# Hybrid decoder step on eight cores: the low parts of all weights made by VectorE, three of them no longer by GpSimd, and the page scores spread further into the key stage

## The chip, the cores and the metric

The kernel runs as one program on the 8 cores of one Trainium2 chip; cores 0 to 3 are on one die, 4 to 7 on the other. The time is device microseconds of the slowest core. The cores don't talk to each other: each gets its inputs ahead and returns its share.

## The reference, cut to what matters

One layer of a decoder in which two groups of heads work side by side on the same normalised input: differential attention (4 heads, softmax of two key maps, the second subtracted with a learned weight) and gated linear attention (GLA, 4 heads, a state per head with a decay that depends on the data). There is a prompt of 1024 tokens with 16 meta tokens ahead, and a sample batch of 8 requests of 4 tokens with 4096 cached positions each, in 32 pages of 128.

```python
hn = rms_norm(h, norm_w)
dq, dk, dv, dg, gq, gk, gv, gg, ga = split(hn @ w_in)      # D = 1024
dq, dk = rms_norm(dq, q_norm_w), rms_norm(dk, k_norm_w)
lg = log_sigmoid(ga @ gla_wa2 + gla_ba) / 16               # decay, rank 16
# group A: a = softmax(q k^T * scale + rel_bias, causal);  o = (a[0] - lam * a[1]) @ v
#          sample: keys and values are 32 cached pages, found by page_table, and the 4 new ones
# group B: S' = exp(b_last) S + sum_s k exp(b_last - b_s) v;  o = q exp(b) S + chunk part
mix = concat(rms_norm(o_d) * (1 - lam_init) * silu(dg), rms_norm(o_g) * silu(gg))
y = h + mix @ w_out
```

All is float32. Besides y the new key and value rows and the final GLA states are returned.

## The kernel before

Each core takes 128 tokens of the prompt and one sample request as its own 132 columns. It works out keys, values and GLA sums for all tokens by itself (9 tiles of tokens: `NT` = 9).

**Three matmuls for one.** To keep the accuracy of float32 with the fast float32r matmul, each operand is split into a high part (rounded to float32r) and a low part (the rest). A product is high x high, low x high and high x low. The weights come as blocks of 256 columns, each in two halves of 512 KB (`raw`, a ring of `NRAW` = 4 halves). ScalarE makes the high part of a half (`split_hi`, L1279, tiles wh), VectorE the low part (`split_lo`, L1587, tiles wl), except the second halves of blocks 3, 4 and 5, which stand in `POOL_LO` and are made by GpSimd (L724) between page gathers. SP orders the load of a half as soon as the low part of the half four places before it is made (`load_w`). `wait_split` holds TensorE until both parts of the half it wants are there.

**Stages.** (1) 9 tiles of tokens are turned, weighed and multiplied by block 0; logits and suffix sums of the decay (`logits`, `suffix`, `add_u`) run between. (2) The own stage: 18 units (`own(n)`, n = 0 to 17), two for each of blocks 1 to 9 (q, dg, gq, gg, gv), each 16 matmuls on the core's own columns (L749, L750). In unit n the second half of block 3 is wanted by n = 4, that of block 4 by n = 6, that of block 5 by n = 8. Each unit is summed by VectorE (L1818), which frees one of three banks. After the units of gv a `state_before` of 24 matmuls follows. (3) The key stage: 18 units (`key_unit(n)`), 9 for each of two key blocks, each 24 matmuls (L743 to L745; the short tile of 20 rows at L755 to L758). ScalarE squares the result (ksq, L1470), VectorE sums it (kss, L1970), ScalarE takes the root, VectorE normalises (kn, L1976), TensorE turns it one unit later (`turn_keys`, L1005) and ScalarE copies it out (kt). (4) The value stage with the softmax of the prompt, then (5) the output projection.

**The decode part hides in stages 2 and 3.** GpSimd gathers the 32 key pages and then the 32 value pages into a ring of `PR` = 7 slots (L714), a gather as soon as the page 7 places before it is used. `score_page(p)` (L966) runs after own unit n or key unit n, by the lists `PAGE_COUNTS` (first list: own units 8 to 17, second: key units from 0). Four pages make a group; its scores lie in bank `group_bank(g)` = (3, 4, 3, 4, 3, 5, 6, 7)[g]. ScalarE copies a full group out (`scores_out`, srow), TensorE turns it (`turn_scores`, L973), and ScalarE copies the turned scores to es (`turned_scores_out`, L1384, semaphore `es_out`). The first page of a group waits where its bank was used before:

```python
if x == 0:
    if group_bank(g) in [group_bank(b) for b in range(g)]:
        pe.wait_ge(es_out, 1 + max(b for b in range(g) if group_bank(b) == group_bank(g)))
```

A group that is full after own unit n is turned after own unit n + 2 if there is one, the last of the own stage after key unit 0; one that is full after key unit n is turned after key unit n + 1. In the key unit, turning comes ahead of the unit's page scores. `turned_scores_out` is the last thing but one that ScalarE does for a unit. When all groups are out: `score_new`, `decode_max` (VectorE, L1924), its transpose (after unit `MXT_AFTER`), the spread (in unit `MXB_IN`), `less_max` (L1934), the exponential (ScalarE, one unit on), `decode_sums` (L1939), the sum over rows (TensorE L1124, after unit `LSB_AFTER`), `decode_weights`. `add_values` (L1101) uses the value pages by `VALUES_AFTER`.

**GLA inside the key stage.** `sample_products` and `chunk_products(heads)` (L1054) follow the units of `A_AFTER`; VectorE masks their results at the start of its next unit (`chunk_masks`, L1882 and L1886), and the products of heads 2 and 3 wait for the masks of heads 0 and 1 (`a_out`).

Engines work their queues in order. Line numbers are those of the profile.

Of the kernel before, what the change touches and what calls it, by code (L numbers as in the profile page):

```python
# [17 lines left out]
F32 = mybir.dt.float32  # L18
# [14 lines left out]
NB, TS = 8, 4  # L33
# [23 lines left out]
GSTACK = 32 + 16  # L57
# [63 lines left out]
def hymba_core(nc):  # L121
# [105 lines left out]
    wa2_lo = a1.take("wa2_lo", [17, CB], F32R)  # L227
# [100 lines left out]
    whi_done, wlo_done, wlo_pool = sem("whi_done"), sem("wlo_done"), sem("wlo_pool")  # L328
# [95 lines left out]
    POOL_LO = [(w, 1) for w in range(3, 6)]  # L424

    def wait_lo(eng, g):

        by_pool = sum(1 for w, x in POOL_LO if 2 * w + x <= g)
        eng.wait_ge(wlo_done, g + 1 - by_pool)
        if by_pool:  # L430
            eng.wait_ge(wlo_pool, by_pool)
# [87 lines left out]
    PAGE_COUNTS = (2, 2, 2, 2, 2, 1, 1, 2, 2, 2), (4, 4, 3, 3)  # L519
# [22 lines left out]
    A_AFTER = {6: (0, 1), 8: (2, 3)}  # L542
    OG_AFTER, ST_AFTER, GSS_AFTER = 10, 12, 14

    NEW_IN, MXT_AFTER, MXB_IN, LSB_AFTER = 6, 6, 7, 9
    VALUES_AFTER = {n: range((n - 8) * NPAGES // (NKV - 8), (n - 7) * NPAGES // (NKV - 8)) for n in range(8, NKV)}
# [45 lines left out]
    def _(sp):  # L592
# [38 lines left out]
        load_x(1)  # L631
        sp.dma_start(tab[:], tab_d).then_inc(table_in, 16)
        sp.dma_start(c4, c4_d).then_inc(table_in, 16)
        load_x(2)
        sp.dma_start(wa2b[:], wa2_d).then_inc(gate_in, 16)
# [63 lines left out]
    def _(pool):  # L699
# [3 lines left out]
        pool.tensor_tensor(wa2_lo[:], wa2b[0:17, :], wa2_hi[0:17, :].bitcast(F32), ALU.subtract).then_inc(gate_in, 1)  # L703
# [16 lines left out]
        for p in range(NPAGES):  # L720
            if p % 2 == 0 and 1 <= p // 2 <= len(POOL_LO):
                w, x = POOL_LO[p // 2 - 1]
                pool.wait_ge(whi_done, 2 * w + x + 1)
                pool.tensor_tensor(half(1, w, x), raw_half(w, x), half(0, w, x).bitcast(F32), ALU.subtract)\  # L724
                    .then_inc(wlo_pool, 1)
# [14 lines left out]
    def _(pe):  # L740
# [68 lines left out]
        def logits(g, suffixes):  # L809
# [10 lines left out]
            pe.matmul(bank[0:r, 7, 0:CB], ga_t[0:17, g % 2, 0:r], wa2_lo[:], start=False, stop=True).then_inc(logit_done, 1)  # L820
# [194 lines left out]

        def key_unit(n):
# [7 lines left out]
            for k in range(KT):  # L1024
# [5 lines left out]
                if k == HK - 1 and n == NEW_IN:  # L1030
                    score_new()
                if k == HK - 1 and n == MXB_IN:
# [4 lines left out]

        def sample_products():

            pe.wait_ge(factor_done, 1)  # L1040
            pe.wait_ge(es_out, NG)
            for hh in range(H):
# [62 lines left out]
        for n in range(NKV):  # L1105
# [7 lines left out]
            if n == 5:  # L1113
                sample_products()
# [459 lines left out]
    def _(dve):  # L1574
# [8 lines left out]
        def split_lo(w, x):  # L1583
            if (w, x) in POOL_LO:
                return
# [656 lines left out]
```

## Time and profile before

| | |
|---|---|
| runs | 332.72, 334.2, 357.5 us; median 334.2 us |
| profiled execution | 334.21 us, of which the span of the slowest core (5) is 332.1 us |
| spans of cores 0 to 7 | 322.5, 325.9, 323.8, 320.3, 328.0, 332.1, 326.9, 329.4 us |
| busy on core 5: matmuls, VectorE, ScalarE, GpSimd | 309.0, 192.2, 157.4, 86.5 us |
| DMA over the span | 147 GB/s |

The profile is of the slowest core. On core 5 the own stage lies at about 88 to 143 us, the key stage at 143 to 237 us, the value stage at 237 to 295 us. "PE" is TensorE, "DVE" VectorE, "ACT" ScalarE, "POOL" GpSimd, "SP" the engine that orders most transfers.

### The profile page before, as it was taken

How to read it: one execution, taken by the hardware profiler on the slowest of the kernel's cores; microseconds unless marked ns; L12 is line 12 of the kernel's file. 1: busy time of each engine (PE TensorE's matmuls, PEld its weight loads, DVE VectorE, ACT ScalarE, POOL GpSimd, SP SyncE). 2: the span in 40 equal slices, each digit the busy share in tenths (PEclk: the TensorE clock that was granted, in tenths of full speed). 3: DMA queues.
4: the chain of work that ended last, by engine and by line, in shares of the span. 5: the costliest groups of instructions: out<-in, count | busy, mean ns of one | idle time of the engine just before them, and what ended most of it. 6: DMA issues, size and time to landing. Idle time of an engine off the chain costs nothing.

```text
span 332.1 us, 6749 instructions; the slowest of 8 cores (320.3 to 332.1 us)
## 1 busy us (share of the span) xinstructions
PE 309.0 (93%) x2681; PEld 272.9 (82%) x2681; DVE 192.2 (58%) x422; ACT 157.4 (47%) x334; POOL 86.5 (26%) x82
## 2 busy tenths in 40 slices
PE   8897999999988899997889999999998999999996
PEld 8676899897877789985679789787776888999996
DVE  3578899875687776654437752152547435452464
ACT  2777766734486355552433343224542434446330
POOL 0220022120259754656510363563000000000000
PEclk9999999999999799999999998999999999999999
DMA  7987979121458999965560353667000001442202
GB/s 205 266 287 173 200 245 227 37 67 57 120 178 253 278 306 311 318 207 182 154 225 0 90 147 104 187 153 291 2 2 5 2 0 62 162 128 63 67 0 67
DMA packets 17731, 48.40 MB, mean 146 GB/s; under 512 B 3176, under 2 KB 6592, under 8 KB 17700
## 3 DMA queue, kind: packets, MB, share of 16 engines
q1 hardware_dynamic: 12580, 31.18, 32.4%
q0 software_dynamic: 5120, 16.78, 16.6%
q8 instruction: 22, 0.36, 0.5%
q14 instruction: 9, 0.07, 0.1%
HBM read 46.54 MB, written 2.20 MB: 147 GB/s over the span
## 4 chain that ended last, share of the span: by engine, by line
PE 58%; DVE 18%; ACT 9%; issue 4%; POOL 4%; another core or an unknown queue 3%; DMA 3%; SPq 0%; DVEq 0%; ACTq 0%
PE bank L743 8%; PE bank L745 7%; PE bank L744 7%; PE bank L749 6%; PE bank L750 6%; PE bank L1207 3%; DMA xraw<-x 3%; PE bank L774 2%; POOL wl L724 2%; PE bank L1167 2%; PE bank L781 2%; PE bank L777 2%; POOL page L714 2%; ACT e L1508 2%
## 5 line engine op out<-in xcount | busy, mean ns | idle before, releaser
L743 PE MATMUL bank<-wh,xt_s 128*128 128x256 f32 x256 | 76.2, 298 | 0.0
L745 PE MATMUL bank<-wl,xt_s 128*128 128x256 f32 x256 | 72.9, 285 | 0.6 <-issue 0.6
L744 PE MATMUL bank<-wh,xt_s 128*128 128x256 f32 x256 | 72.8, 284 | 0.0
L743 PEld LDWEIGHTS bank<-wh,xt_s 128*128 128x128 f32 x256 | 49.0, 192 | 4.3 <-issue 3.6
L745 PEld LDWEIGHTS bank<-wl,xt_s 128*128 128x128 f32 x256 | 49.2, 192 | 0.8 <-issue 0.8
L744 PEld LDWEIGHTS bank<-wh,xt_s 128*128 128x128 f32 x256 | 49.2, 192 | 0.0
L1587 DVE TENSOR_TENSOR wl<-raw,wh 128x1024 fp32r<-128x1024 f32 (+1 forms) x27 | 34.1, 1266 | 19.2 <-ACT wh L1279 13.6
L714 POOL DMA_INDIRECT page<-kpool,idx x32 | 34.9, 1091 | 34.7 <-PE bank L856 14.7
L749 PE MATMUL bank<-xt_s,wh 128*128 128x264 f32 x144 | 38.9, 304 | 4.2 <-POOL wl L724 3.9
L714 POOL DMA_INDIRECT page<-vpool,idx x32 | 31.7, 989 | 41.2 <-PE bank L1101 32.4
L750 PE MATMUL bank<-xt_s,wl 128*128 128x264 f32 x144 | 36.8, 290 | 0.0
L1279 ACT ACTIVATE wh<-raw 128x1024 fp32r<-128x1024 f32 (+1 forms) x30 | 31.4, 1053 | 7.8 <-DMA raw<-w 6.1
L749 PEld LDWEIGHTS bank<-xt_s,wh 128*128 128x128 f32 x144 | 28.0, 194 | 7.1 <-issue 4.8
L750 PEld LDWEIGHTS bank<-xt_s,wl 128*128 128x128 f32 x144 | 28.0, 195 | 0.1
L1470 ACT ACTIVATE ksq<-bank 128x256 f32<-128x256 f32 (+1 forms) x18 | 6.9, 381 | 41.0 <-PE bank L745 27.6
L1970 DVE TENSOR_REDUCE kst<-ksq 128x4 f32<-128x256 f32 (+1 forms) x18 | 7.5, 418 | 30.4 <-ACT ksq L1470 29.9
L711 POOL CAST xnh<-xraw 128x1024 fp32r<-128x1024 f32 (+1 forms) x8 | 10.2, 1270 | 49.8 <-PE bank L745 44.8
L1548 ACT ACTIVATE vt<-bank,rs 128x256 f32<-128x256 f32 (+1 forms) x18 | 8.5, 472 | 29.5 <-PE bank L745 27.8
L743 PE MATMUL bank<-kh,xnh 128*128 128x256 f32 x56 | 16.1, 287 | 0.0
L1976 DVE TENSOR_TENSOR kn<-bank,kst 128x256 f32<-128x256 f32 (+1 forms) x18 | 7.6, 423 | 14.2 <-ACT kst L1476 8.7
L744 PE MATMUL bank<-kh,xnl 128*128 128x256 f32 x56 | 15.7, 281 | 0.0
L745 PE MATMUL bank<-kl,xnh 128*128 128x256 f32 x56 | 15.7, 280 | 0.0
(346 smaller groups left out, 671.2 us busy)
## 6 DMA issues: line engine op xcount, KB each, us to landing
raw<-w SPq DMA_DIRECT2D x34, 512.0 KB
xraw<-x SPq DMA_DIRECT2D x8, 512.0 KB, 10.2
xr<-xf SPq DMA_DIRECT2D x6, 512.0 KB, 11.2
raw<-w SPq DMA_DIRECT2D x2, 544.0 KB
skew_d<-band_d SPq DMA_DIRECT2D x4, 192.0 KB
xres<-xt SPq DMA_DIRECT2D x1, 528.0 KB, 3.5
yt<-ys SPq DMA_DIRECT2D x4, 132.0 KB
bias<-skew_d SPq DMA_DIRECT2D x2, 256.0 KB, 4.9
```

The costliest lines, as they stand in the source:

```text
L711: pool.tensor_copy(xnh[0:r, n % 3, :], xraw[0:r, visit(j) % NX, :]).then_inc(xn_hi, 1)
L714: pool.indirect_dma_start(page[:, n % PR, :], None, pool_d, bass.IndirectOffsetOnAxis(ap=idx[:, p:p + 1], axis=0)).then_inc(page_in[n % PR ...
L743: pe.matmul(out, ah, bh, start=start, stop=False)
L744: pe.matmul(out, al, bh, start=False, stop=False)
L745: return pe.matmul(out, ah, bl, start=False, stop=stop)
L749: pe.matmul(out, weights(0, w)[:, k, c], moving, start=start, stop=False)
L750: return pe.matmul(out, weights(1, w)[:, k, c], moving, start=False, stop=stop)
L1207: ins = pe.matmul(head_out(h), vt[0:r, i, h * DV:(h + 1) * DV], pt[0:r, PT_SLOT[h], x, :], start=(x == 0), stop=(x == NT - 1))
L1279: act.activation(half(0, w, x), raw_half(w, x), ACT.Copy).then_inc(whi_done, 1)
L1548: act.activation(vt[0:r, i, b * CB:(b + 1) * CB], v_bank(n)[0:r, :], ACT.Copy, scale=rs[0:r, KV_R, i:i + 1])\
L1587: dve.tensor_tensor(half(1, w, x), raw_half(w, x), half(0, w, x).bitcast(F32), ALU.subtract)\
L1976: dve.tensor_tensor(g4(kn[0:r, n % 3, :]), g4(bank[0:r, n % 2, 0:CB]), kst[0:r, n % 2, 2, :].unsqueeze(2).to_broadcast([r, 4, DK]), ALU.mu ...
```

## The change

- `POOL_LO` goes, and with it `wlo_pool`: VectorE makes the low parts (3,1), (4,1) and (5,1) too, in their place in its queue.
- `PAGE_COUNTS`: own units 8 to 17 score 14 pages (1, 1, 1, 1, 1, 1, 2, 2, 2, 2) and not 18, key units 0 to 5 score 3 each, and not units 0 to 3 (4, 4, 3, 3). So groups 0, 1, 2 are full after own units 11, 14, 16, group 3 after key unit 0, and so on.
- `A_AFTER`, `NEW_IN`, `MXT_AFTER`, `MXB_IN`, `LSB_AFTER` and `VALUES_AFTER` move by one unit, apart from the chunk products of heads 2, 3, which stay after unit 8. The sample products move from after unit 5 to the middle of unit 7.
- The second logit matmul reads 96 rows and not 17 (rows 48 on are zero in both parts of wa2), and the input wa2b has 96 rows and is loaded ahead of tab, c4 and x(2).

```diff
--- before.py
+++ after.py
@@ -54,7 +54,7 @@
 STACK = 32 + EXT
 DEEP = 64 + EXT
 WARM = (18, 6)
-GSTACK = 32 + 16
+GSTACK = 96
 XAT = [KT * sum(XWIDE[:n]) for n in range(NT)]
 NEAR = P + EXT + P
 FAR = TOK - NEAR
@@ -224,7 +224,7 @@
     ga_t = a1.take("ga_t", [GSTACK, 2, P], F32R)
     wa2b = a1.take("wa2b", [GSTACK, CB])
     wa2_hi = a1.take("wa2_hi", [GSTACK, CB], F32R)
-    wa2_lo = a1.take("wa2_lo", [17, CB], F32R)
+    wa2_lo = a1.take("wa2_lo", [GSTACK, CB], F32R)
     labs = a1.take("labs", [P, 2, CB])
     lg_ring = a1.take("lg_ring", [P, 2, CB])
     lgsum = a1.take("lgsum", [P, CB])
@@ -325,7 +325,7 @@
     diag_r, rb_done, rb_out, xo_done, own_hi, own_lo, kv_scales = (
         sem(n) for n in ("diag_r", "rb_done", "rb_out", "xo_done", "own_hi", "own_lo", "kv_scales"))
     xhi_done, xlo_done, xn_hi, xn_done = sem("xhi_done"), sem("xlo_done"), sem("xn_hi"), sem("xn_done")
-    whi_done, wlo_done, wlo_pool = sem("whi_done"), sem("wlo_done"), sem("wlo_pool")
+    whi_done, wlo_done = sem("whi_done"), sem("wlo_done")
     zg_done, zs_done = sem("zg_done"), sem("zs_done")
     ga_done, ga_out, logit_done = sem("ga_done"), sem("ga_out"), sem("logit_done")
     l1p_done, lg_done, lgsum_done = sem("l1p_done"), sem("lg_done"), sem("lgsum_done")
@@ -421,14 +421,9 @@
         at = x * NRAW * HK * CB // 2 if w == 0 else raw_at(w, x)[0] * HK * CB
         return raw[:, at:at + HK * width(w)]
 
-    POOL_LO = [(w, 1) for w in range(3, 6)]
-
     def wait_lo(eng, g):
 
-        by_pool = sum(1 for w, x in POOL_LO if 2 * w + x <= g)
-        eng.wait_ge(wlo_done, g + 1 - by_pool)
-        if by_pool:
-            eng.wait_ge(wlo_pool, by_pool)
+        eng.wait_ge(wlo_done, g + 1)
 
     def wait_split(pe, w, x=1):
 
@@ -516,7 +511,7 @@
 
 
     PAGES_FROM = 8
-    PAGE_COUNTS = (2, 2, 2, 2, 2, 1, 1, 2, 2, 2), (4, 4, 3, 3)
+    PAGE_COUNTS = (1, 1, 1, 1, 1, 1, 2, 2, 2, 2), (3, 3, 3, 3, 3, 3)
     upto = [sum((PAGE_COUNTS[0] + PAGE_COUNTS[1])[:n]) for n in range(len(PAGE_COUNTS[0] + PAGE_COUNTS[1]) + 1)]
     assert upto[-1] == NPAGES
     PAGES_IN_OWN = {n: range(upto[n - PAGES_FROM], upto[n - PAGES_FROM + 1]) for n in range(PAGES_FROM, NOWN)}
@@ -539,11 +534,11 @@
 
         return bank[rows_, group_bank(g), 0:PAGE]
 
-    A_AFTER = {6: (0, 1), 8: (2, 3)}
+    A_AFTER = {7: (0, 1), 8: (2, 3)}
     OG_AFTER, ST_AFTER, GSS_AFTER = 10, 12, 14
 
-    NEW_IN, MXT_AFTER, MXB_IN, LSB_AFTER = 6, 6, 7, 9
-    VALUES_AFTER = {n: range((n - 8) * NPAGES // (NKV - 8), (n - 7) * NPAGES // (NKV - 8)) for n in range(8, NKV)}
+    NEW_IN, MXT_AFTER, MXB_IN, LSB_AFTER = 7, 7, 8, 10
+    VALUES_AFTER = {n: range((n - 9) * NPAGES // (NKV - 9), (n - 8) * NPAGES // (NKV - 9)) for n in range(9, NKV)}
 
     SCORES_AFTER = {n: (n // NCH, n % NCH) for n in range(NCH * H)}
     TURN_AFTER = {3 * h + 4 + b: (h, b) for h in range(H) for b in range(len(TURN))}
@@ -629,10 +624,10 @@
         sp.dma_start(cc[:, 0:P + KT], cc_d[:, 0:P + KT]).then_inc(first_in, 16)
         load_w0(1)
         load_x(1)
+        sp.dma_start(wa2b[:], wa2_d).then_inc(gate_in, 16)
         sp.dma_start(tab[:], tab_d).then_inc(table_in, 16)
         sp.dma_start(c4, c4_d).then_inc(table_in, 16)
         load_x(2)
-        sp.dma_start(wa2b[:], wa2_d).then_inc(gate_in, 16)
         load_xf(3)
         load_x(3)
         sp.dma_start(cc[:, P + KT:], cc_d[:, P + KT:]).then_inc(const_in, 16)
@@ -700,7 +695,7 @@
         pool.wait_ge(gate_in, 16)
         pool.tensor_copy(wa2_hi[:], wa2b[:]).then_inc(gate_in, 1)
         pool.wait_ge(gate_in, 17)
-        pool.tensor_tensor(wa2_lo[:], wa2b[0:17, :], wa2_hi[0:17, :].bitcast(F32), ALU.subtract).then_inc(gate_in, 1)
+        pool.tensor_tensor(wa2_lo[:], wa2b[:], wa2_hi[:].bitcast(F32), ALU.subtract).then_inc(gate_in, 1)
         for n in range(NU):
 
             j = n + 1
@@ -718,11 +713,6 @@
         pool.wait_ge(idx_done, 1)
         pool.wait_ge(u_done, NU)
         for p in range(NPAGES):
-            if p % 2 == 0 and 1 <= p // 2 <= len(POOL_LO):
-                w, x = POOL_LO[p // 2 - 1]
-                pool.wait_ge(whi_done, 2 * w + x + 1)
-                pool.tensor_tensor(half(1, w, x), raw_half(w, x), half(0, w, x).bitcast(F32), ALU.subtract)\
-                    .then_inc(wlo_pool, 1)
             if p >= PR:
                 pool.wait_ge(score_done, p - PR + 1)
             gather(kpool, p, p)
@@ -817,7 +807,7 @@
             if suffixes >= 1:
                 pe.wait_ge(ed_done, suffixes)
             pe.matmul(bank[0:r, 7, 0:CB], ga_t[:, g % 2, 0:r], wa2_hi[:], start=True, stop=False)
-            pe.matmul(bank[0:r, 7, 0:CB], ga_t[0:17, g % 2, 0:r], wa2_lo[:], start=False, stop=True).then_inc(logit_done, 1)
+            pe.matmul(bank[0:r, 7, 0:CB], ga_t[:, g % 2, 0:r], wa2_lo[:], start=False, stop=True).then_inc(logit_done, 1)
 
         def suffix(j):
 
@@ -1013,6 +1003,16 @@
                                 qd8[:, h, :], start=True, stop=True)
             ins.then_inc(new_done, 1)
 
+        def sample_products():
+
+            pe.wait_ge(factor_done, 1)
+            pe.wait_ge(es_out, NG)
+            for hh in range(H):
+                g = slice(DK * (hh % 2), DK * (hh % 2) + DK)
+                ins = pe.matmul(bank[0:TS, 5 + hh % 2, hh // 2 * TS:(hh // 2 + 1) * TS], fs[g, 1, hh // 2, :],
+                                fs[g, 0, hh // 2, :], start=True, stop=True)
+            ins.then_inc(a_done, 1)
+
         def key_unit(n):
             b, i, r, t = kv_at(n)
             w = FIRST["k"] + b
@@ -1029,21 +1029,12 @@
                                 weights(0, w)[:, k, :], weights(1, w)[:, k, :], k == 0, k == KT - 1)
                 if k == HK - 1 and n == NEW_IN:
                     score_new()
+                    sample_products()
                 if k == HK - 1 and n == MXB_IN:
 
                     pe.wait_ge(diag_done, 1)
                     pe.matmul(misc[:, MXB], ones[0:32, :], dsm[:, 8:40], start=True, stop=True).then_inc(mxb_done, 1)
             ins.then_inc(k_done, 1)
-
-        def sample_products():
-
-            pe.wait_ge(factor_done, 1)
-            pe.wait_ge(es_out, NG)
-            for hh in range(H):
-                g = slice(DK * (hh % 2), DK * (hh % 2) + DK)
-                ins = pe.matmul(bank[0:TS, 5 + hh % 2, hh // 2 * TS:(hh // 2 + 1) * TS], fs[g, 1, hh // 2, :],
-                                fs[g, 0, hh // 2, :], start=True, stop=True)
-            ins.then_inc(a_done, 1)
 
         def chunk_products(heads):
 
@@ -1110,8 +1101,6 @@
                 turn_scores(TURN_S_AFTER[n])
             for p in PAGES_AFTER.get(n, ()):
                 score_page(p)
-            if n == 5:
-                sample_products()
             if n in A_AFTER:
                 chunk_products(A_AFTER[n])
             if n == MXT_AFTER:
@@ -1581,8 +1570,6 @@
             dve.wait_ge(dve_chain, link[0])
 
         def split_lo(w, x):
-            if (w, x) in POOL_LO:
-                return
             dve.wait_ge(whi_done, 2 * w + x + 1)
             dve.tensor_tensor(half(1, w, x), raw_half(w, x), half(0, w, x).bitcast(F32), ALU.subtract)\
                .then_inc(wlo_done, 1)
@@ -1611,7 +1598,7 @@
                 dve.wait_ge(logit_done, g - 1)
             dve.tensor_copy(ga_t[0:16, g % 2, 0:r], bank[0:16, 6, 0:r]).then_inc(ga_out, 1)
             dve.wait_ge(ga_out, 2 * g + 1)
-            dve.tensor_tensor(ga_t[32:GSTACK, g % 2, 0:r], bank[0:16, 6, 0:r], ga_t[0:16, g % 2, 0:r].bitcast(F32),
+            dve.tensor_tensor(ga_t[32:48, g % 2, 0:r], bank[0:16, 6, 0:r], ga_t[0:16, g % 2, 0:r].bitcast(F32),
                               ALU.subtract).then_inc(ga_out, 1)
 
         def log_decay(g):
@@ -1955,7 +1942,7 @@
         split_lo(FIRST["k"] + 1, 1)
         for n in range(NKV):
             b, i, r, t = kv_at(n)
-            if n == 6:
+            if n == NEW_IN:
                 sample_masks()
             if n - 1 in A_AFTER:
                 for h in A_AFTER[n - 1]:
@@ -2217,7 +2204,7 @@
               "cols": arr(np.stack([arr(v).reshape(P) for v in (q_norm_w, k_norm_w, diff_norm_w, gla_norm_w)], axis=1)),
               "lam_qk": arr(np.concatenate([arr(lam_q).reshape(1, P), arr(lam_k).reshape(1, P)], axis=1)),
               "wa2b": arr(np.concatenate([arr(gla_wa2)[0], arr(gla_ba).reshape(1, CB), np.zeros((15, CB), np.float32),
-                                          arr(gla_wa2)[0]]))}
+                                          arr(gla_wa2)[0], np.zeros((48, CB), np.float32)]))}
     maps = []
     for c in range(NCORES):
         own = x_prompt[c * P:(c + 1) * P]
```

## Rows read from the trace of the kernel before

**Rows 1.** The page, busy time by engine
```profile
PE 309.0 (93%) x2681; PEld 272.9 (82%) x2681; DVE 192.2 (58%) x422; ACT 157.4 (47%) x334; POOL 86.5 (26%) x82
```

**Rows 2.** Table of cores: medians of the two dies
```profile
die 0 (median of its cores): 323.1 us, clock 0.993
die 1 (median of its cores): 328.7 us, clock 0.992
```

**Rows 3.** Waits of TensorE, core 5: total us, times, longest
```profile
PE bank L749 <- POOL wl L724: 3.9, 3, 1.8
PE bank L966 <- issue: 2.1, 4, 1.0
PE bank L1005 <- DVE kn L1976: 1.9, 3, 1.1
```

**Rows 4.** Low parts by engine: ns min/median/max
```profile
L724 POOL TENSOR_TENSOR wl<-raw,wh x3: 2366/2376/2381, 94.8 to 106.5; 128x1024 fp32r<-128x1024 f32 x3
...
L1587 DVE TENSOR_TENSOR wl<-raw,wh x27: 1215/1225/2256, 5.8 to 288.8; 128x1024 fp32r<-128x1024 f32 x25, 128x1088 fp32r<-128x1088 f32 x2
```

**Rows 5.** Timeline of TensorE: start, us, instruction, idle before
```profile
97.36 0.36 PE L749 MATMUL bank<-xt_s,wh 128*128 128x264 f32 x1 [1.38 <-POOL wl L724]
```

**Rows 6.** Timeline of VectorE, own stage
```profile
96.17 0.88 DVE L1806 SCALAR_TENSOR_TENSOR utl<-bank,cc_s,uth 128x256 fp32r<-128x256 f32 x2 [1.11 <-ACT uth L1390]
...
101.46 0.43 DVE L1818 TENSOR_REDUCE go<-bank 128x132 f32<-128x264 f32 x1 [2.01 <-PE bank L750]
101.81 2.26 DVE L1587 TENSOR_TENSOR wl<-raw,wh 128x1024 fp32r<-128x1024 f32 x1
...
106.08 3.02 DVE L1847 COPY qd<-qt 64x16 f32<-64x16 f32 x2
```

**Rows 7.** Timeline of ScalarE: the high part (3,1)
```profile
93.70 1.05 ACT L1279 ACTIVATE wh<-raw 128x1024 fp32r<-128x1024 f32 x1
```

**Rows 8.** Core 5 by stretches: busy, granted clock, DMA share, GB/s
```profile
111.00:114.00 3.00, 3.00 (x18) 2.95 (x15) 1.84 (x4) 1.37 (x2) 2.73 (x3) 0.54 1.02 292
```

**Rows 9.** Timeline of TensorE, pages in key units 0, 1
```profile
145.47 1.08 PE L966 MATMUL bank<-page,qd 128*32 128x128 f32 x32
...
152.11 0.73 PE L966 MATMUL bank<-page,qd 128*32 128x128 f32 x17 [0.97 <-issue]
```

**Rows 10.** Timeline of ScalarE, key units 0 and 1
```profile
149.42 0.25 ACT L1384 ACTIVATE es<-bank 128x128 f32<-128x128 f32 x1
...
152.25 0.38 ACT L1470 ACTIVATE ksq<-bank 128x256 f32<-128x256 f32 x1 [2.41 <-remote]
```

**Rows 11.** Timeline of TensorE, behind key units 6, 7 and 8
```profile
174.57 0.38 PE L1005 MATMUL bank<-cc_s,kn 128*128 128x128 f32 x2
...
179.80 0.38 PE L1005 MATMUL bank<-cc_s,kn 128*128 128x128 f32 x2
...
184.94 0.84 PE L1101 MATMUL bank<-page,es 128*8 128x128 f32 x24 [0.59 <-ACT es L1463]
```

**Rows 12.** Timeline of VectorE, key units 7 and 8
```profile
179.70 1.25 DVE L1886 COPY atl<-bank 64x64 f32<-64x64 f32 x7
...
182.53 1.24 DVE L1934 TENSOR_TENSOR es<-es,bank 128x1056 f32<-128x1056 f32 x1
...
186.74 2.07 DVE L1939 TENSOR_REDUCE dstat<-es 128x32 f32<-128x1056 f32 x1
```

**Rows 13.** Timeline of TensorE: one pair of logit matmuls
```profile
23.17 0.38 PE L819 MATMUL bank<-wa_hi,ga_t 48*128 48x256 f32 x1
23.48 0.38 PE L820 MATMUL bank<-wa_lo,ga_t 17*128 17x256 f32 x1
```

**Rows 14.** Timeline of GpSimd: two gathers
```profile
90.50 0.95 POOL L714 DMA_INDIRECT page<-kpool,idx  x1 [0.27 <-issue]
...
97.37 1.98 POOL L714 DMA_INDIRECT page<-kpool,idx  x1 [0.15 <-issue]
```

**Rows 15.** Timeline of SP's queue: the order of wa2b
```profile
5.03 0.67 SPq L635 DMA_DIRECT2D wa2b<-wa2b  x1
```

## The prediction

> **What bounds the kernel now.** I read the page's busy times first [rows 1]: the matmul side of TensorE is busy 309.0 of 332.1 us, so at most 23 us are waits, and an edit counts only by what TensorE waits for, or by the clock it is granted. Then the table of cores [rows 2]: the time is that of the slowest core, 5, and the cores of die 1 are about 5 us behind those of die 0. Then who TensorE waited for [rows 3]: GpSimd's low parts 3.9 us in three waits, 2.1 us in the page scores with no releaser named ("issue"), 1.9 us for normalised keys, 0.6 us for the decode exponentials. The timelines of the own stage and of the key stage say where these lie, and what would be late next.
>
> The sum is made against the profiled execution: span 332.1 us, 2.1 us outside it, 334.2 us; the median of the runs is also 334.2 us.
>
> **Part 1, low parts to VectorE.** GpSimd takes 2.37 us for one half of a block, VectorE 1.22 us [rows 4]. TensorE stood 3.9 us for the three, at most 1.8 for one [rows 3]. On VectorE I lay the new queue out by its own rows [rows 6] and the high parts that ScalarE makes ahead [rows 7].
> - (3,1): its high part is ready at 94.8. VectorE has ended unit 2's reduction at 95.0 and then stood until 96.2 for ScalarE's uth: the split fits into that hole, and is done at 96.2, against the 97.3 of now. TensorE gets there at 97.36 - 1.38 = 96.0 [rows 5]: it waits 0.3 instead of 1.4.
> - (4,1): high part ready about 98.8, VectorE done about 100.1, TensorE gets there after four half units of 1.0 and the query squares of 0.7, at 101.0: no wait. VectorE stood 2.0 us idle here, so it costs nothing.
> - (5,1): high part about 103.9 (ScalarE has to finish the query roots first), VectorE done 105.2, TensorE there at 105.0: about 0.3.
> So 3.9 us become about 0.7 with switching: -3.2. VectorE's load hardly grows: three splits of 1.22 come, but its own split of 2.26 us and its two small copies of 3.02 us [rows 6] run beside GpSimd's splits and should go back to 1.2 and some 0.4.
>
> The clock: after the third wait core 5 was granted 0.54 of full speed, 2.4 GHz, over 111 to 114 [rows 8], so mostly the lower level of 1.2 GHz: 3.0 x 0.46 = 1.4 us lost. With the waits gone I take this as gone: -1.4 (between -1.7, with the edges of that stretch, and 0).
>
> What is late next: units 9 to 13 now score one page each, not two, so a unit takes 16 x 0.122 + 0.3 = 2.3 us instead of 2.7, and the chain ScalarE high part, VectorE low part, sigmoid steps runs alternately for each unit. Carrying the order of those queues on from 105.2, low part (6,1) comes at 111.6 against a need at 110.6, and (7,1) at 117.2 against 116.3. Part of it is lost again anyway where unit 14 on is long; I take +1.0, between 0 and +2.
>
> **Part 2, the pages.** 18 of 32 pages are scored in the own stage now, 14 after; the other four move to the key stage, at 0.25 us each [rows 9], so nothing in total. But the groups of four pages move with them. Group 4 (pages 16 to 19) uses the same bank 3 as group 2, and its first page waits until ScalarE has copied group 2 out (es_out 3). Now group 2 is turned in own unit 16 and page 16 comes in own unit 17: free. After, group 2 is full only in own unit 16, so it is turned in key unit 0 and copied at the end of ScalarE's steps for that unit, while page 16 is the third page of the same unit 0. ScalarE's copy of that place ends at 149.67 [rows 10], because two high parts, the fold and the square of unit 0 stand ahead of it. TensorE is at the place at 145.47 + two pages of 0.25 = 145.97 [rows 9]: it stands 3.8 us, in front of key unit 1 and all that is behind. In return a wait of 0.4 us for kn before the next turn goes (one of the three of [rows 3]). Net +3.4 us. This is the largest new term. It may cost the clock too: waits of at most 1.8 us were followed by the lower level, so one of 3.8 us should be; I take +1.4, between 0 and +1.7.
>
> What comes back: in key units 1 and 2, with four pages each, core 5 stood 0.97 us [rows 9] and three shorter times, 2.1 in all [rows 3], and ScalarE began the squares 2.4 us late with an unknown releaser [rows 10]; the longest kn wait, 1.1 us in unit 5 [rows 3], follows another such hold. With three pages a unit, and with 3.8 us in which the gathers run ahead, the pages have long landed. I take 2.1 + 1.1 = -3.2. Bounds: 0 if the holds aren't about pages, -5 if all that separates the dies here goes.
>
> **Part 3, the decode chain one unit later.** The scores end in unit 5, and score_new, maximum, exponential and reciprocal each move by one unit; the chunk masks don't fully: heads 2, 3 still come after unit 8, and their masks stand in VectorE's unit 9 ahead of decode_sums. From the rows of now [rows 11, 12], counted from the end of unit 7 (unit 6 now): masks of heads 0, 1 end at 179.70 + 1.25 - 174.57 = 6.4. Now a whole unit lies between; after, TensorE wants them at the end of unit 8, at 179.80 - 174.57 + 0.2 = 5.4. Wait 0.9 (0 to 1.5). Then VectorE does kn(8) (1.65), less_max (1.24), the masks of heads 2, 3 (3.2), kn(9) (1.65), decode_sums (2.07): ends at 16.2. TensorE wants the sums after unit 10, at 6.4 + 1.2 + 2.9 + 0.3 + 0.8 + 2.9 + 0.3 = 14.8. Wait 1.4 (0 to 2.5). The 0.59 us for es [rows 11] go, since the values start a unit later. Sum +1.7. The 32 value pages in nine units instead of ten cost the same matmuls; their gathers have seven slots and two units' time, 0 to +0.5.
>
> **Part 4, one answer.** Sample products move by two units: 0.25 us either way. The second logit matmul takes 96 rows for 17: rows 48 and 17 both take 0.38 us now [rows 13], so 0. The wa2b load doubles to 96 KB and goes ahead of tab, c4 and x(2) in SP's queue; 48 KB more at some 200 GB/s is 0.25 us, one DMA order 0.67 us [rows 15]. TensorE doesn't wait for x(2) now: +0.2 (0 to 0.7).
>
> One rule speaks against part 1. Gathers that begin under a VectorE split take up to 1.98 us instead of 0.95 on GpSimd [rows 14]. The Trainium skill (SBUF — State Buffer, section SBUF: two separate sides) says that a VectorE instruction with two SBUF inputs holds that pair for its whole length against a GpSimd one that reads SBUF. By that rule three more gathers are delayed, and it makes the last rival below, 337.2 us.
>
> **Sum.** -3.2 - 1.4 + 1.0 + 3.4 + 1.4 - 3.2 + 1.7 + 0.2 = -0.1: 334.2 becomes 334.1 us, 334 in round numbers.
>
> **Rivals.**
> - *Unit 0's wait hides or the holds of die 1 vanish whole.* For it: nothing else loads in that stretch, and the gathers run ahead. The -3.2 becomes -5, the clock stays up (-1.4), one of the VectorE waits of part 3 doesn't come (-1.2): 329.7 us.
> - *Slower: the hold falls on ScalarE in unit 0.* Mechanism: the copy of group 2 that releases page 16 stands behind all ScalarE steps of unit 0, and on die 1 ScalarE was held 2.4 us one unit later. If that hold is one of time and not of pages, it delays the copy and so TensorE: +2.4, and the -3.2 isn't got: 339.7 us. It decides as soon as the copy ends later than TensorE's arrival, which it does by 3.8 us already.
> - *The low parts come no earlier*, since VectorE is in order and waits for ScalarE: 3.9 us stay as waits for VectorE, +3.2: 337.3 us. Against it: the holes of 1.1 and 2.0 us [rows 6].
> - *The gathers starve.* Three more gathers are 1.03 us longer, and TensorE waits for a page in the own stage: 337.2 us. Against it: no page was waited for there, with twice the pages per unit.
>
> **How the numbers follow.** Forecast 0.56 (its own range 331.5 to 336.5); faster rival 0.15; ScalarE's hold 0.16; no earlier low parts 0.09; gathers 0.04. Range 329.5 to 340: it takes in all but the far ends of the first two. A measurement tells about 2% from no change, 6.7 us here: faster by that needs the first rival and more, 0.06; slower needs the hold and a lost clock, 0.12; within 0.82.
>
> **What the profile after would show.** TensorE's waits for low parts from VectorE, under 1 us in all before unit 9; a wait of some 3.8 us in the page scores of key unit 0, released by ScalarE's es copy; no "issue" waits in key units 1 and 2; new waits before the chunk products of heads 2, 3 and at the decode sums; own stage shorter by 4 to 5 us, of which 1.0 are pages. I am wrong if the wait of unit 0 isn't there, or if the dies still differ by 5 us.

## The result and the profile after

The changed kernel takes 338.6 us (median of 4 runs, 338.1 to 338.9), beside 335.2 us for the kernel before in the same comparison. The ratio is 1.014, with an interval of 1.010 to 1.018. Run again on another chip it was 1.017 (1.004 to 1.030), with medians of 339.6 and 334.1 us. The prediction said 334 us and no difference that a measurement can tell. The time is inside its range, but the change makes the kernel slower by 1.4%. The profiled execution took 338.4 us, with a span of 336.3 us on the slowest core, 7 (before: 332.1 on core 5). Medians below can hold runs in which a die was disturbed; the ratios leave them out.

TensorE is as busy as before [rows 1], and the two dies are still 4.0 us apart [rows 2], both later than before. The page's first part and the table of cores:

```profile
PE 308.5 (92%) x2681; PEld 275.1 (82%) x2681; DVE 191.1 (57%) x425; ACT 157.1 (47%) x334; POOL 83.7 (25%) x79
...
die 0 (median of its cores): 329.9 us, clock 0.987
die 1 (median of its cores): 333.9 us, clock 0.984
```

The waits of TensorE on core 7, in the form of [rows 3]:

```profile
PE bank L956 <- ACT es L1373: 3.7, 1, 3.7
PE bank L739 <- DVE wl L1574: 2.6, 5, 0.8
PE bank L1002 <- ACT es L1373: 2.5, 1, 2.5
PE bank L733 <- issue: 2.1, 3, 1.1
PE bank L809 <- DVE ga_t L1601: 2.0, 2, 1.2
...
PE bank L1113 <- issue: 1.0, 1, 1.0
...
PE bank L1045 <- DVE atl L1873: 0.5, 1, 0.5
```

Line 956 is the page score (966 before), 739 a matmul of the own stage (749), 1002 score_new (1012), 733 a matmul of a key unit (743), 809 the logits (819), 1113 the decode sums (1124), 1045 the chunk products of a pair of heads. The low parts are waited for 2.6 us, not 0.7. The wait at page 16 is there, at 3.7. The waits at score_new and at the logits had no place in the prediction.

The place of the 3.7 us, in TensorE's timeline (columns: start, duration, instruction, idle before it) and in ScalarE's. This answers to [rows 9, 10]:

```profile
140.23 0.28 PE L956 MATMUL bank<-page,qd 128*32 128x128 f32 x2
144.22 0.66 PE L956 MATMUL bank<-page,qd 128*32 128x128 f32 x8 [3.71 <-ACT es L1373]
```

```profile
138.54 2.00 ACT L1268 ACTIVATE wh<-raw 128x1024 fp32r<-128x1024 f32 x2
...
142.35 0.37 ACT L1459 ACTIVATE ksq<-bank 20x256 f32<-20x256 f32 x1 [1.41 <-DVE bank L1955]
...
143.83 0.25 ACT L1373 ACTIVATE es<-bank 128x128 f32<-128x128 f32 x1
```

The order is the one that the prediction laid out: two high parts of a weight block, the fold with VectorE, the square, the two steps of the root, and only then the copy that sets page 16 free. What follows the wait shows in the same core by stretches (busy us of each engine, then the granted clock, the DMA share and GB/s), of which [rows 8] is a row before:

```profile
137.00:141.00 4.00, 3.51 (x41) 2.82 (x39) 2.06 (x3) 2.87 (x4) 2.29 (x3) 1.00 0.68 225
141.00:144.00 3.00, 0.00 (x0) 0.00 (x0) 1.77 (x4) 1.14 (x5) 1.62 (x2) 0.93 0.45 138
144.00:148.00 4.00, 3.78 (x23) 3.43 (x24) 0.77 (x2) 0.23 (x2) 0.94 (x1) 0.50 0.46 133
148.00:152.00 4.00, 4.00 (x41) 3.42 (x41) 0.46 (x2) 1.15 (x4) 0.49 (x1) 0.70 0.01 2
152.00:156.00 4.00, 4.00 (x52) 3.54 (x51) 2.79 (x6) 0.45 (x3) 3.07 (x3) 1.00 0.59 156
```

Read the count of matmuls (x23 against x52) beside the clock: from 144 the granted clock is 0.50, the level of 1.2 GHz, and key unit 1 takes from 144.8 to 150.1, 5.3 us where it takes 3.1 at the level of 2.4 GHz.

To say where time went I cut every core's span at three places: the start of the last prefix product (end of the front), the first turn of the values (end of the own stage), and the norm sums of the chunk outputs behind key unit 14. Means over the eight cores, in us; the key stage also by die:

| kernel | front | own stage | key stage | die 0 / die 1 | rest | mean span |
|---|---|---|---|---|---|---|
| before | 87.2 | 54.6 | 72.8 | 69.6 / 76.1 | 111.4 | 326.1 |
| after | 84.4 | 52.3 | 81.9 | 79.4 / 84.4 | 113.3 | 331.9 |
| after, second chip | 85.2 | 52.4 | 81.4 | 84.0 / 78.8 | 112.6 | 331.6 |

So front and own stage together are 5.1 us shorter, and the key stage is 9.1 longer.

### The profile page after: what moved, and what is told of

Read it like the earlier page. It is cut to its first block, busy times and chain, and to the rows that moved or that the text cites. A ratio compares the mean times of both kernels' runs of the same rounds, so it can differ in the third digit from the quotient of the medians.

```text
span 336.3 us, 6671 instructions; the slowest of 8 cores (325.5 to 336.3 us)
## 1 busy us (share of the span) xinstructions
PE 308.5 (92%) x2681; PEld 275.1 (82%) x2681; DVE 191.1 (57%) x425; ACT 157.1 (47%) x334; POOL 83.7 (25%) x79
## 4 chain that ended last, share of the span: by engine, by line
PE 60%; DVE 21%; ACT 10%; issue 5%; another core or an unknown queue 3%; DVEq 0%; ACTq 0%
PE bank L733 9%; PE bank L735 9%; PE bank L734 8%; PE bank L739 5%; DVE wl L1574 5%; PE bank L740 4%; PE bank L1196 3%; PE bank L863 3%; PE bank L1092 2%; PE bank L1156 2%; PE bank L764 2%; PE bank L767 2%; PE bank L771 2%; ACT e L1497 2%
## 5 line engine op out<-in xcount | busy, mean ns | idle before, releaser
L733 PE MATMUL bank<-wh,xt_s 128*128 128x256 f32 x256 | 77.8, 304 | 2.1 <-issue 2.1
L735 PE MATMUL bank<-wl,xt_s 128*128 128x256 f32 x256 | 74.4, 291 | 0.0
L734 PE MATMUL bank<-wh,xt_s 128*128 128x256 f32 x256 | 74.3, 290 | 0.0
L733 PEld LDWEIGHTS bank<-wh,xt_s 128*128 128x128 f32 x256 | 50.6, 198 | 5.0 <-issue 4.2
L734 PEld LDWEIGHTS bank<-wh,xt_s 128*128 128x128 f32 x256 | 51.0, 199 | 1.5 <-issue 1.5
L735 PEld LDWEIGHTS bank<-wl,xt_s 128*128 128x128 f32 x256 | 50.8, 198 | 0.0
L709 POOL DMA_INDIRECT page<-kpool,idx x32 | 37.1, 1159 | 53.4 <-PE bank L956 33.3
L1574 DVE TENSOR_TENSOR wl<-raw,wh 128x1024 fp32r<-128x1024 f32 (+1 forms) x30 | 36.7, 1227 | 21.6 <-ACT wh L1268 18.5
L739 PE MATMUL bank<-xt_s,wh 128*128 128x264 f32 x144 | 37.9, 298 | 3.0 <-DVE wl L1574 2.6
L740 PE MATMUL bank<-xt_s,wl 128*128 128x264 f32 x144 | 35.9, 284 | 0.0
L739 PEld LDWEIGHTS bank<-xt_s,wh 128*128 128x128 f32 x144 | 27.1, 188 | 6.2 <-issue 4.4
L1459 ACT ACTIVATE ksq<-bank 128x256 f32<-128x256 f32 (+1 forms) x18 | 6.9, 383 | 51.1 <-PE bank L735 35.9
L706 POOL CAST xnh<-xraw 128x1024 fp32r<-128x1024 f32 (+1 forms) x8 | 12.1, 1506 | 47.3 <-PE bank L735 40.3
```

The source lines that it names most:

```text
L706: pool.tensor_copy(xnh[0:r, n % 3, :], xraw[0:r, visit(j) % NX, :]).then_inc(xn_hi, 1)
L709: pool.indirect_dma_start(page[:, n % PR, :], None, pool_d, bass.IndirectOffsetOnAxis(ap=idx[:, p:p + 1], axis=0)).then_inc(page_in[n % PR ...
L733: pe.matmul(out, ah, bh, start=start, stop=False)
L734: pe.matmul(out, al, bh, start=False, stop=False)
L735: return pe.matmul(out, ah, bl, start=False, stop=stop)
L739: pe.matmul(out, weights(0, w)[:, k, c], moving, start=start, stop=False)
```

## The experiments

There were twelve runs of eleven kernels, one of them the unaltered changed kernel (a2); the other bank ran twice, and its row is the second run. Their stage means, each from one profiled execution, in the same form; the ratio is to the kernel before on the same chip:

| kernel | front | own | key | die 0 / die 1 | rest | span | ratio (interval) |
|---|---|---|---|---|---|---|---|
| e2 low parts | 87.3 | 52.2 | 72.9 | 75.9 / 70.0 | 111.3 | 323.8 | 0.997 (0.989 to 1.005) |
| e3 gate weights | 85.3 | 55.3 | 73.1 | 76.6 / 69.7 | 111.7 | 325.4 | 0.996 (0.992 to 1.001) |
| e5 rows alone | 85.5 | 54.5 | 73.4 | 77.0 / 69.8 | 111.3 | 324.8 | one execution |
| e6 order alone | 86.9 | 54.2 | 73.0 | 76.3 / 69.6 | 111.5 | 325.6 | one execution |
| e4 both parts | 85.3 | 51.8 | 72.8 | 75.4 / 70.2 | 111.3 | 321.2 | 0.990 (0.983 to 0.996) |
| e7 + later steps | 85.4 | 52.2 | 73.9 | 76.7 / 71.1 | 114.2 | 325.6 | 0.990 (0.977 to 1.003) |
| a2 after | 85.2 | 52.4 | 81.4 | 84.0 / 78.8 | 112.6 | 331.6 | 1.017 (1.004 to 1.030) |
| e1 other bank | 85.0 | 52.1 | 76.7 | 79.3 / 74.1 | 113.5 | 327.3 | 0.999 (0.995 to 1.004) |
| e11 group 2 sooner | 85.3 | 51.1 | 76.7 | 79.3 / 74.1 | 114.0 | 327.2 | 0.998 (0.995 to 1.000) |
| e9 busy in the wait | 85.2 | 52.3 | 79.4 | 81.8 / 77.0 | 113.1 | 330.0 | 1.008 (1.002 to 1.013) |
| e10 24 page loads | 87.3 | 55.4 | 69.9 | 70.3 / 69.6 | 110.2 | 322.8 | one execution |

**The wait at page 16: another bank.** In the changed kernel:

```diff
-        return (3, 4, 3, 4, 3, 5, 6, 7)[g]
+        return (3, 4, 3, 4, 7, 5, 6, 3)[g]
```

> The changed kernel, with page group 4 scored into bank 7 (free since the front) and group 7 into bank 3, so that page 16 no longer waits for ScalarE's third copy of the turned scores. Theory A (this wait and the low clock behind it are the loss): the wait of 3.71 us at the first page of key unit 0 goes, and key unit 1, which took 5.3 us on core 7 at the lower clock, takes 3.1 again: 3.7 + 2.2 = 5.9 us off 338.6, so about 333, and a granted clock of 0.99 on all cores. Theory B (ScalarE's work of key units 0 to 3 is the pace, whoever waits): the wait comes back at the next bank or key tile, the waits of the matmuls on ScalarE in units 1 to 3 grow by 3 us, and the time stays between 337 and 339.

Measured: 335.6 us beside 334.7 in a first run (4 executions of it, no ratio), so I ran it again next to the changed kernel, with that kernel as its base:

> The changed kernel once more, unaltered, as the base for the three that follow on the same chip. 338 to 339 beside 334 to 335 of the kernel before, a ratio of 1.010 to 1.018; the wait of 3.7 us in key unit 0 on every core. If which die is the slower one belongs to the chip and not to the kernel, the same die is slower here in both kernels by 3 to 8 us.

> Page group 4 in bank 7 and group 7 in bank 3, on the same chip as the changed kernel. Theory A: 5 to 6 us less than the changed kernel (the wait of 3.7 and the low clock behind it), a ratio to the kernel before of 0.995 to 1.000. Theory B (chip to chip differences made the first look at it seem faster): the ratio is 1.010 or more.

Measured: 339.6 us for the changed kernel, 333.1 for the one with the other bank, beside 334.1 before: 6.5 us by the slowest core. The mean span is 4.3 us shorter and the key stage 4.7. The timeline of core 7, where page scores now run from group to group, and the new wait behind them:

```profile
141.91 0.86 PE L956 MATMUL bank<-page,qd 128*32 128x128 f32 x24
...
146.47 0.30 PE L995 MATMUL bank<-cc_s,kn 20*128 20x20 f32 x2 [0.65 <-DVE kn L1963]
```

Theory A holds: the wait of 3.7 us and the low clock behind it go, and the key stage gets 4.7 us back, after the 0.7 us that TensorE now waits for the keys of unit 0. Theory B, that ScalarE is the pace whoever waits, falls.

**The same wait, removed by the order of the pages.** In the changed kernel, with the banks as they were (the turn of group 2 then falls into own unit 17, and its place in key unit 0 is taken out):

```diff
-    PAGE_COUNTS = (1, 1, 1, 1, 1, 1, 2, 2, 2, 2), (3, 3, 3, 3, 3, 3)
+    PAGE_COUNTS = (2, 2, 2, 2, 1, 1, 1, 1, 1, 1), (3, 3, 3, 3, 3, 3)
-    TURN_S_AFTER = {0: GOWN - 1, **{n + 1: g for n, g in LAST_AFTER.items()}}
+    TURN_S_AFTER = {**{n + 1: g for n, g in LAST_AFTER.items()}}
```

> The changed kernel with the same 14 pages in the own stage in another order, 2, 2, 2, 2, 1, 1, 1, 1, 1, 1, so that the third group is scored a unit sooner, turned in own unit 17 and copied before key unit 0. The banks are as in the changed kernel. Theory A (the wait is a matter of when group 2 is done, not of how many pages are left): the wait at page 16 is under 0.5 us, and the ratio to the kernel before is 0.995 to 1.000, as with the other bank. Theory G (pages moved into the key stage cost by their number): 1.008 or more.

Measured: 333.8 us, ratio 0.998, key stage 76.7 us, as with the other bank. Theory G falls: most of the loss comes from group 2 being full one unit too late for the bank that group 4 wants. The number of pages isn't free either: with the old counts (e7 below) the key stage is another 2.8 us shorter, of which the four page scores are 1.1.

This order shows one thing more. It has 14 pages in the own stage like the changed kernel, but two in each of units 8 to 11, where the changed kernel has one. Its own stage takes 51.1 us against 52.3, and TensorE's waits for low parts are 1.2 us in the mean of the cores against 2.4.

**The clock behind the wait.** In the changed kernel, ahead of the wait at page 16, matmuls that nothing needs:

```diff
+                if g == 4:
+                    pe.wait_ge(gvn_out, 2)
+                    keep_busy(16)
                 if group_bank(g) in [group_bank(b) for b in range(g)]:
```

> The changed kernel with 16 matmuls of ones (128x128, into the idle bank 7) just ahead of the wait at page 16; they are work that no output needs. Theory A (the clock falls because TensorE stands still for 3.7 us): the wait shrinks to under 1 us, the page follows at the same moment, the granted clock stays at its upper level in units 0 and 1, and 2 to 2.5 us of the changed kernel's time goes: 336.3. Theory D (the clock falls with whatever else the kernel does there): the low stretch stays and so does the time, 338 to 339.

Measured: 337.4 us against 339.6, key stage 79.4 against 81.4. TensorE's timeline on core 6, and that core by stretches; line 863 is the filler, 959 the page score:

```profile
139.24 3.84 PE L863 MATMUL bank<-ones 128*128 128x128 f32 x32
143.01 0.43 PE L959 MATMUL bank<-page,qd 128*32 128x128 f32 x8
```

```profile
140.00:144.00 4.00, 4.00 (x41) 3.68 (x40) 2.34 (x5) 1.37 (x5) 1.67 (x3) 1.00 0.58 187
144.00:148.00 4.00, 4.00 (x50) 3.52 (x50) 0.42 (x1) 0.98 (x4) 1.07 (x2) 1.00 0.22 71
148.00:152.00 4.00, 4.00 (x52) 3.63 (x51) 3.25 (x7) 1.27 (x6) 3.15 (x3) 1.00 0.52 162
```

The same core of the changed kernel on the same chip:

```profile
144.00:148.00 4.00, 2.00 (x14) 1.65 (x15) 1.33 (x4) 1.37 (x5) 1.65 (x2) 0.60 0.52 140
148.00:152.00 4.00, 4.00 (x22) 3.87 (x20) 0.00 (x0) 0.03 (x1) 0.00 (x0) 0.55 0.23 66
```

The page comes no sooner, and the clock stays at its upper level. The other cores agree: in both traces of the changed kernel a stretch at 0.50 begins between 142 and 146 us on each of the eight, and with the filler on none. Averaged over the key stage and the cores, the granted clock is 0.95 in both traces of the changed kernel, 0.98 with the filler or with the other bank, and 0.99 before. So the fall is the price of standing still, about 2.0 us on top of the 3.7, and theory D falls.

**Low parts alone.** In the kernel before:

```diff
-    POOL_LO = [(w, 1) for w in range(3, 6)]
+    POOL_LO = []
```

> The kernel before with part one of the change alone: VectorE makes all low parts. Theory A: the waits of 3.9 us for GpSimd's low parts in the own stage go and 0.7 of them comes back, and 1.4 us of low clock goes with them: 335.2 - 4.6 = about 330.6, no less than 331 to 332 if the clock falls elsewhere. Theory B (what is gained there is given back as holds in the key stage on the cores of die 1, since ScalarE sets its pace): the turn of the values starts 3 us earlier, and the end stays at 334 to 336.

Measured: 332.5 us beside 334.7. By the slowest core the ratio can't be told from 1, but the own stage is 2.4 us shorter and the mean span is 323.8 against 324.8 to 326.1 in the kernels with the old low parts. The key stage is as long as before, so nothing is given back there, as theory B had it; but 2.3 us of mean span are half of theory A's 4.6. The waits of TensorE in the own stage on core 5, above those of e3, where GpSimd still makes three of the parts:

```profile
PE bank L749 <- DVE wl L1587: 1.3, 3, 0.6
```

```profile
PE bank L749 <- POOL wl L724: 3.9, 3, 1.8
```

**The gate's weights.** In the kernel before, transfer ahead of the tables and 96 rows:

```diff
-GSTACK = 32 + 16
+GSTACK = 96
...
-            pe.matmul(bank[0:r, 7, 0:CB], ga_t[0:17, g % 2, 0:r], wa2_lo[:], start=False, stop=True).then_inc(logit_done, 1)
+            pe.matmul(bank[0:r, 7, 0:CB], ga_t[:, g % 2, 0:r], wa2_lo[:], start=False, stop=True).then_inc(logit_done, 1)
```

> The kernel before with the gate's weights alone changed: their transfer ahead of the tables, and 96 rows in place of 48 and 17. Theory A (the front was held by that transfer and the GpSimd work behind it): the last prefix product starts 2 to 2.5 us earlier, as in the changed kernel, and the time is 335.2 - 2.3 = about 333. Theory B (the earlier front came of the low parts or of chance): no step of the front moves by over 0.5 us, and the time is 335 to 335.5, as the prediction's +0.2 had it.

Measured: 333.5 us beside 334.7, and the front ends at 85.3 against 87.2 us. The gain is there, but not yet its cause, so order and rows each ran alone:

> The kernel before with the transfer of the gate's weights ahead of the tables, and still 48 and 17 rows. Theory A (the front was held by the late transfer, behind which GpSimd's casts of the prefix keys stood): the last prefix product starts at 84.5 to 86 us on most cores, as it does with order and rows changed, 2 us before the 86.4 to 87.2 of the kernel before. Theory B (the rows do it): it starts at 86.5 to 87.5.

> The kernel before with 96 rows for the gate's weights and products, and the transfer where it was. Theory A: the last prefix product starts no earlier than in the kernel before, 86.4 to 87.5 us, perhaps 0.2 later. Theory B (the rows do it): 84.5 to 86.

Measured: with the order alone the front ends at 86.9, with the rows alone at 85.5 us. My theory A fell: the transfer of the weights was never the limit. TensorE's timeline around one pair of logit matmuls, the old rows on core 5 of e6:

```profile
43.15 0.66 PE L781 MATMUL bank<-wl,xt_s 128*128 128x272 f32 x4
43.73 0.38 PE L819 MATMUL bank<-wa_hi,ga_t 48*128 48x256 f32 x1
44.05 0.38 PE L820 MATMUL bank<-wa_lo,ga_t 17*128 17x256 f32 x1
44.35 0.77 PE L774 MATMUL bank<-wh,xt_s 128*128 128x272 f32 x4
44.96 0.67 PE L777 MATMUL bank<-wh,xt_s 128*128 128x272 f32 x4
```

and 96 rows on core 5 of e5:

```profile
40.75 0.66 PE L781 MATMUL bank<-wl,xt_s 128*128 128x272 f32 x4
41.25 0.28 PE L819 MATMUL bank<-wa_hi,ga_t 96*128 96x256 f32 x1
41.38 0.28 PE L820 MATMUL bank<-wa_lo,ga_t 96*128 96x256 f32 x1
41.49 0.67 PE L774 MATMUL bank<-wh,xt_s 128*128 128x272 f32 x4
42.00 0.66 PE L777 MATMUL bank<-wh,xt_s 128*128 128x272 f32 x4
```

Look at the starts, not at the durations. With 96 rows the pair follows at 0.13 and 0.11 us and the whole piece takes 42.00 - 40.75 = 1.25 us. With 48 and 17 rows the starts are 0.32 and 0.30 apart, the matmuls on both sides give up their overlap too, and the piece takes 1.81. Eight pairs are 4.5 us; in e5 some of it comes back as waits for ga_t, and 1.7 us are left at the end of the front.
**Both parts together, and the later steps.** e4 is the kernel before with the edits of e2 and e3:

> The kernel before with the low parts by VectorE and the changed gate weights together, but the page counts and the places of the decode steps as they were. Theory A: the two gains add, 335.2 - 4 - 2.3 = 329, and everything over that in the changed kernel (9 us) comes from the page counts and the shifted steps. Theory B (holds in the key stage absorb what the stages before them gain): 333 to 335, and the changed page counts cost only 4 us.

Measured: 330.6 us beside 334.7, ratio 0.990. This one beats both kernels. Front and own stage together take 137.1 us, where the changed kernel's two traces have 136.7 and 137.6, and the key stage is 72.8 us as before. Theory A holds in kind (the two gains add to 4.7 us in these two stages, not to 6.3), theory B falls. e7 is the changed kernel with the old page counts, that is e4 with the decode steps a unit later:

```diff
-    PAGE_COUNTS = (1, 1, 1, 1, 1, 1, 2, 2, 2, 2), (3, 3, 3, 3, 3, 3)
+    PAGE_COUNTS = (2, 2, 2, 2, 2, 1, 1, 2, 2, 2), (4, 4, 3, 3)
```

> The changed kernel with the page counts of the kernel before, so that only the steps of the decode chain stand a unit later, beside the earlier front and the low parts by VectorE. Theory A (the shifted steps cost their own waits: 0.8 for the masks, 1.0 for the sums, some 1.5 at the value pages): 2.5 to 3 us over the version without the shifts, which had a ratio of 0.990, so about 0.998. Theory C (the shift costs nothing, all of the loss is in the page counts): 0.990.

Measured: 331.3 us beside 334.1, the same ratio of 0.990, with a wide interval. Theory A had 0.998 and theory C 0.990, and the interval takes in both. The stage means say 1.1 us more in the key stage and 2.9 more in the rest; they are of the slowest of its four executions, where those of e4 are of one of its fastest. Part of it is in core 5's waits from the key stage on:

```profile
PE bank L1092 <- DMA page<-vpool,idx: 2.5, 2, 2.3
...
PE bank L1113 <- DVE dstat L1926: 1.0, 1, 1.0
PE bank L1045 <- DVE atl L1873: 0.8, 1, 0.8
```

The rest takes 112.6 to 114.2 us in all seven profiled executions with the later steps, and 111.3 to 111.7 in the six without them that have all their pages. So the later steps cost 0.9 us or more there (112.6 against 111.7), which the ratios of e4 and e7, with such intervals, can't show. The value pages are part of it: TensorE's waits for them are 2.1 us in the mean of the cores in e7 and 0.7 in e4. The larger loss is that of the page counts: 339.6 - 331.3 = 8.3 us on one chip.

**The slower die.** In the kernel before, transfers of pages stop after 24, and the products of the later pages use what is left in their buffers:

```diff
         def gather(pool_d, p, n):
+            if n >= FETCHED:
+                return
```

> The kernel before with only the first 24 of its 64 page transfers; the products of the later pages run on whatever stands in their buffers, so its output is not the reference's. From key unit 2 on no page is on its way. Theory E (one die waits for its pages, or for other things behind them in the DMA queues): from the turn of the values to the norm sums of the chunk outputs the slower die takes 75 to 78 us in every kernel so far and the other one 70; here both take 69.5 to 70.5. Theory F (that die is held by something else, the stores or its clock): the slower die still takes 74 or more.

Measured: the key stage takes 70.3 us on die 0 and 69.6 on die 1, and the table of cores reads

```profile
die 0 (median of its cores): 323.9 us, clock 0.993
die 1 (median of its cores): 322.4 us, clock 0.995
```

where e4, with all its pages, has

```profile
die 0 (median of its cores): 324.0 us, clock 1.000
die 1 (median of its cores): 318.4 us, clock 1.000
```

Theory E holds: the pages in flight separate the dies. Whether TensorE waits there for the pages themselves or for other transfers beside them, this run doesn't say. The 0.7 us left are those of cores 0 and 1, which have a stretch at the lower clock in the key stage (71.1 us, the six others 69.6). And which die it is doesn't come from the kernel: it is die 1 in the traces of [rows 2] and of the changed kernel, and die 0 in every profiled execution of this section with all its pages, on two chips, in the unaltered changed kernel as in the others; the kernel before, run beside them, has some 332 against 324 us by the slowest core of each die.

## Why the prediction was wrong

Three steps failed: the credit for the holds of the slower die, the wait at score_new, which had no term, and the size of the gain from the low parts. Point by point, by the prediction's own terms; measured numbers are stage means over the cores unless a row is named.

- *Low parts, -3.2 and -1.4 of clock.* The mechanism is right, the size too large: by themselves they are -2.4 to -3.5 us and not -4.6 (own stage, e2 against before, e4 against e3). The waits were to fall from 3.9 to 0.7; in the mean of the cores they are 1.3 in e2 and e7 and 1.0 in e4. The clock came back, but only five of the eight cores had a stretch at the lower clock in the own stage to begin with; e2, e4 and the changed kernel have none. The own stage, which should have been 4 to 5 us shorter, is shorter by 2.3.
- *Pages moved, "so nothing in total", and +1.0 for units 9 to 13.* Together these two were right. Four pages went into the key stage at full cost, but the own stage with them gone (52.3) is no shorter than with them (52.2 in e7). Page scores had covered the time in which VectorE made the low parts, and pages taken out are replaced by waits: 2.4 against 1.3 us in the mean of the cores (2.6 against 0.7 on core 7), so 1.1 for my +1.0. e11, which keeps two pages in each of units 8 to 11, doesn't pay it.
- *The wait at page 16, +3.4.* Right: 3.7 us on every core, with the releaser named; the prediction's own rows give 149.67 - 145.97 = 3.7, not 3.8.
- *The clock behind it, +1.4.* Right in direction, too small: 2.0 by e9, against an upper bound of 1.7.
- *The holds of the slower die, -3.2.* This is the step that failed outright. The dies differ in the key stage by 5.0 us after and by 6.5 before, so 1.5 came back at most. TensorE still stands 2.1 us with no releaser on core 7, now in later units. The prediction named this as its test: "if the dies still differ by 5 us". They differ by 4.0 in the medians of the spans. The mechanism (pages) was right, by e10. That fewer pages a unit would cure it was wrong: units 4 and 5 now have three pages each, and the holds stand in units 4 to 6.
- *The decode chain, +1.7.* Its waits are there, 1.0 at the sums for 1.4 and 0.5 to 0.8 at the masks for 0.9. What was missing is score_new, a wait that the prediction put at nothing: on the slower die it stands 2.0 to 2.5 us, 0.4 to 0.6 on the other, since the last scores end two units later (unit 5 for unit 3) and score_new only one. e7, with the old page counts and the same later steps, doesn't stand there on any core. The value pages, in nine units instead of ten, are waited for 0.8 to 3.6 us, 1.7 in the mean against 0.7 before, where I had 0 to 0.5.
- *The gate's weights, +0.2.* Wrong in sign: -1.7 to -1.9. I read the two durations of 0.38 us in [rows 13] and not the 0.31 between the starts. The order of the transfers, for which I had the +0.2, gives 0.3 us in its one execution, and in the other sense.

The sum of -0.1 stands against +5.8 in mean span, or +4.2 on the slowest core. It would be further off without the gate's 1.9 us, which I hadn't foreseen: that part is luck. The rivals: low parts no earlier (337.3) didn't happen, nor did gathers that starve the own stage (no core of the changed kernel waits for a page there, and the median gather of key pages takes 0.95 us in both traces). ScalarE's hold in unit 0 (339.7) is close in time, but not by its mechanism: the copy was late by the 3.7 us of its own queue, no more. I had given the forecast a chance of 0.56 on two credits of -3.2 each, of which one came smaller and the other hardly at all.

Of the key stage's 9.1 us, 3.7 of wait, 2.0 of clock, 1.1 for four pages [rows 9] and 1.1 for the later steps make 7.9. The wait at score_new adds 1.4 in the mean of the cores and comes from the page counts, as e7 shows; e1 and e11, without the wait at page 16, have it too. On three of the four cores of the slower die a second stretch at 0.50 begins just behind it, at 176 to 178 us. On the other side the waits for keys fall from 1.6 to 0.2 us. What that second stretch costs, and how the last 1 us or so divides, no run isolates. Why pages hold one die of each chip more than the other wasn't tried.

## What to carry to other kernels

When work moves between stages, ask of each unit it leaves what it was covering there, and of each buffer in rotation which earlier group has to be out of it: here one unit's delay in filling a group cost 3.7 us of wait and 2.0 us of clock, and one changed bank number took back 4.7 us of the key stage. Don't book a gain against the difference between dies or cores of one execution before you know that the kernel makes it. Read starts as well as durations, wherever a small matmul stands between large ones.

## What the runs showed of the hardware

- Matmuls of 48 and 17 contraction rows among those of 128 take 0.3 us from start to start, where 96 rows take 0.12; padding with rows of zeros is faster by 0.56 us a pair.
- After a stand of 3.7 us TensorE was granted 0.50 of its clock on all eight cores, and ran key unit 1 in 5.3 us instead of 3.1 on core 7; with the same gap filled by useless matmuls, no such stretch followed on any core.
- The indirect page transfers hold one die of a chip for 5 to 7 us more than the other in the key stage. In the kernel before half of the 6.5 us is idle time of TensorE (5.0 us against 1.7), most of it with no releaser in the trace; the other half is matmul time. Without page transfers from key unit 2 on 0.7 us are left of the difference.
